# Second query tile of an attention stage: where the softmax denominators are summed

**Profile.** How to read it: one execution, slowest core, us unless ns; L and a number is a source line. 1 busy time by engine, 2 the same in 40 slices (tenths; PEclk the granted TensorE clock), 3 DMA queues, 4 the chain that set the end, 5 groups by cost and what they waited for, 6 DMA issues and landing times.

```text
span 3230.6 us, 47494 instructions; the slowest of 8 cores (3212.7 to 3230.6 us)
## 1 busy us (share of the span) xinstructions
PE 3105.3 (96%) x15407; PEld 1486.3 (46%) x15407; DVE 1477.9 (46%) x2468; ACT 934.6 (29%) x1511; POOL 948.2 (29%) x960
## 2 busy tenths in 40 slices
PE   5899999899999999999999999997999999999997
PEld 3455555444444444444444444443444444444444
DVE  4232423663666356656665565536332232233226
ACT  3122212564443244343434434121101000100113
POOL 1144220210001455565665566243200000000006
PEclk8999999999999999999999999999999999999999
DMA  9486627553106554454444544547444444444343
GB/s 198 122 177 131 153 61 126 122 143 89 53 34 231 145 109 97 101 108 103 108 103 95 104 103 85 120 122 262 130 77 73 74 77 79 79 78 75 73 88 118
DMA packets 104383, 357.64 MB, mean 111 GB/s; under 512 B 9680, under 2 KB 61008, under 8 KB 72784
## 3 DMA queue, kind: packets, MB, share of 16 engines
q0 software_dynamic: 22992, 163.62, 28.9%
q1 hardware_dynamic: 74240, 161.61, 16.6%
q10 hardware_dynamic: 6912, 29.36, 2.6%
HBM read 474.06 MB, written 52.49 MB: 163 GB/s over the span
## 4 chain that ended last, share of the span: by engine, by line
PE 88%; DMA 6%; DVE 2%; issue 2%; ACT 1%; POOL 1%; SPq 0%; ACTq 0%; DVEq 0%; POOLq 0%
PE ps L1083 27%; PE ps L1101 26%; PE ps L797 11%; PE ps L769 6%; PE ps L861 3%; PE ps L806 3%; PE ps L849 3%; PE ps L972 3%; PE ps L975 3%; DMA xq<-x_ext 2%; DMA wring<-w_out_b 1%; DMA Vs<-vst 1%; PE ps L1118 1%; PE ps L869 1%; DMA KV<-Vs 1%
## 5 line engine op out<-in xcount | busy, mean ns | idle before, releaser
L1083 PE MATMUL ps<-h2T,wring 128*128 128x512 bf16 x4096 | 926.7, 380 | 1.2 <-DVE X L1771 1.2
L1101 PE MATMUL ps<-aT,wringb 128*128 128x512 bf16 x3840 | 866.9, 379 | 0.0
L1083 PEld LDWEIGHTS ps<-h2T,wring 128*128 128x128 bf16 x4096 | 400.7, 98 | 477.0 <-issue 4.7
L1101 PEld LDWEIGHTS ps<-aT,wringb 128*128 128x128 bf16 x3840 | 375.0, 98 | 444.1 <-issue 0.4
L2031 POOL TENSOR_TENSOR accm<-accm,Pm 128x512 f32<-128x512 f32 (+3 forms) x416 | 435.4, 1047 | 208.6 <-ACT Pm L1268 184.9
L797 PE MATMUL ps<-hT,W 128*128 128x512 bf16 x2048 | 481.3, 381 | 0.0
L1867 DVE TENSOR_TENSOR X<-X,ps 128x512 f32<-128x512 f32 x480 | 323.0, 685 | 295.7 <-PE ps L1101 295.7
L1268 ACT ACTIVATE Pm<-Tm,NEGF 128x512 bf16<-128x512 f32 x448 | 302.7, 676 | 494.3 <-DVE Tm L1569 268.4
L1569 DVE SCALAR_TENSOR_TENSOR Tm<-ps,Fm 128x512 f32<-128x512 f32 x448 | 283.3, 633 | 295.1 <-PE ps L849 262.6
L1395 ACT ACTIVATE aT<-ps 128x512 bf16<-128x512 f32 x256 | 152.2, 595 | 853.3 <-DVE ps L1862 852.9
L1862 DVE SCALAR_TENSOR_TENSOR ps<-ps,R 128x512 f32<-128x512 f32 x256 | 178.8, 698 | 443.3 <-PE ps L1083 442.2
(11 more groups left out here) (186 smaller groups left out, 2304.1 us busy)
## 6 DMA issues: line engine op xcount, KB each, us to landing
wring<-w_ff POOLq DMA_DIRECT2D x64, 1024.0 KB, 8.4
wringb<-w_ff POOLq DMA_DIRECT2D x63, 1024.0 KB, 8.4
wring<-w_out_b SPq DMA_DIRECT2D x32, 1024.0 KB, 5.8
xq<-x_ext SPq DMA_DIRECT2D x16, 1024.0 KB, 14.5
xq<-x_own SPq DMA_DIRECT2D x16, 1024.0 KB, 10.1
X<-x_own SPq DMA_DIRECT2D x16, 1024.0 KB, 15.9
KVm<-KTs SPq DMA_DIRECT2D x56, 256.0 KB, 4.1
KVm<-Vs SPq DMA_DIRECT2D x56, 256.0 KB, 4.9
```

The source lines that it names most:

```text
L1083: ins = e.matmul(ps[PS_FF[m_f1(p, fg, n) % 3]][:], lhsT=wring[piece % 3][:, c, j * 128:(j + 1) * 128], rhs=h2T[hf][:, c, :], start=(c == 0 ...
L1101: ins = e.matmul(ps[PS_FF[m % 3]][:], lhsT=wring2[piece % 3][:, c, j * 128:(j + 1) * 128], rhs=aT[:, hf, c, :], start=(c == 0), stop=(c == 7))
```

**Old kernel.**

- runs: 3232.25 us median (3232.1 lowest)
- profiled execution, its own time: 3232.21 us
- span of its slowest core (all cores 3212.7 to 3230.6): 3230.6 us
- TensorE busy: 3105.3 us (96%)
- VectorE / ScalarE / GpSimd busy: 1477.9 / 934.6 / 948.2 us
- 620 to 640 us: TensorE / VectorE / ScalarE / GpSimd busy of 20 us: 17.65 / 14.07 / 11.39 / 2.11
- 640 to 660 us: the same: 17.35 / 14.04 / 11.66 / 3.38
- 700 to 720 us: the same: 19.68 / 12.46 / 12.75 / 5.34

**Task.**

```python
s = jnp.einsum('bqhd,bkhd->bhqk', qi, k) * scale
s = s + Fq[..., :, None] - F[:, :, None, :]
s = jnp.where(causal[None, None], s, -jnp.inf)
p = jax.nn.softmax(s, axis=-1)          # exp(s) / sum over keys of exp(s)
return jnp.einsum('bqhk,bkhd->bqhd', p.astype(v.dtype), v)
# x is (4, 4096, 2048) float32, 8 heads of 128
```

**Change tried.** The units of q = 1 (8 heads) have 8 unmasked items, all 512 columns wide, and 8 masked ones. The 8 unmasked ones are now added up by GpSimd (7 adds) into a buffer of their own, `accq`, split into two bf16 halves `hlq`, and entered by two ones matmuls ahead of the unit's last one; the masked ones keep their ones matmuls, each right after its PV. `exp` waits for GpSimd's add where the buffer's last item was an unmasked one of q = 1. `square` of the unit before goes from item 4 to item 9, behind the split. q = 0, 2 and 3 compute as before.

```diff
+    accq = at(oF + 4 * KB, "accq", [128, 512], F32)
+    hlq = at(oF + 6 * KB, "hlq", [128, 2, 512], BF16)
+    N_ADD = 8
+    sums_to = []
+    for it in items:
+        sums_to.append((sums_to[-1] if sums_to else 0) + (it[0] == 0 or (it[0] == 1 and it[2] >= N_ADD)))
+    N_SUMS = sums_to[-1]
...
-        adds_to.append((adds_to[-1] if adds_to else 0) + (it[0] >= 2 and it[2] > 0))
+        adds_to.append((adds_to[-1] if adds_to else 0) + (it[2] > 0 if it[0] >= 2 else it[0] == 1 and 0 < it[2] < N_ADD))
...
-    def sums_at(n, last):
+    def sums_at(q, n):
+        if q == 1:
+            return (n,) if n >= N_ADD else ()
         ks = {3: (0,), 4: (1, 2), 5: (3, 4), 6: (5, 6)}
...
# TensorE, sum_one
-                if n == 0 and u >= 1:
+                begins = n == (N_ADD if q == 1 else 0)
+                if begins and u >= 1:
                     e.wait_ge(s_lnl, u)
-                e.matmul(ps[PS_M][:, c0:512], lhsT=ones_b[:], rhs=p_buf(i)[:, 0:512 - c0], start=(n == 0), stop=(n == nkb - 1)).then_inc(s_L, 1)
+                if q == 1 and n == nkb - 1:
+                    e.wait_ge(s_hl, u - NH + 1)
+                    e.matmul(ps[PS_M][:], lhsT=ones_b[:], rhs=hlq[:, 0, :], start=False, stop=False)
+                    e.matmul(ps[PS_M][:], lhsT=ones_b[:], rhs=hlq[:, 1, :], start=False, stop=False)
+                e.matmul(ps[PS_M][:, c0:512], lhsT=ones_b[:], rhs=p_buf(i)[:, 0:512 - c0], start=begins, stop=(n == nkb - 1)).then_inc(s_L, 1)
...
# ScalarE, exp
                     if st == 0:
-                        e.wait_ge(s_L, before + 1)
+                        if items[before][0] == 1 and items[before][2] < N_ADD:
+                            e.wait_ge(s_acc, adds_to[before] + (items[before][2] == 0))
+                        else:
+                            e.wait_ge(s_L, sums_to[before])
...
# GpSimd, add
-                a = accm[u % 2]
+                a = accq if q == 1 else accm[u % 2]
+                if n == 1 and q == 1 and u > NH:
+                    e.wait_ge(s_hl, u - NH)
...
# GpSimd, split
-                a, m = accm[u % 2], u - 2 * NH
+                a, hl = (accq, hlq) if u < 2 * NH else (accm[u % 2], hlm)
                 e.wait_ge(s_acc, adds_to[unit_last[u]])
...
+                elif NH < u < 2 * NH:
+                    e.wait_ge(s_L, sums_to[unit_last[u - 1]])
...
# GpSimd, attention_steps
+                    elif u >= NH:
+                        if n < N_ADD:
+                            add(i)
+                        if n == N_ADD:
+                            split(u)
-                    if n == 4 and u > 16 * st:
+                    if n == (N_ADD + 1 if NH <= u < 2 * NH else 4) and u > 16 * st:
                         square(u - 1)
```

More of the change, by code:

```diff
@@ L642, in _ @@
             e.wait_ge(s_PV, first[2])
-            e.wait_ge(s_L, first[2])
+            e.wait_ge(s_L, N_SUMS)
             for dst, src in ((lng_b[:], lng_d[0:1, :].partition_broadcast(128)), (lnb_b[:], lnb_d[0:1, :].partition_broadcast(128)),
@@ L866, in sum_one @@
                 u = unit_of(i)
-                if n == 0 and u >= 1:
+                begins = n == (N_ADD if q == 1 else 0)
+                if begins and u >= 1:
                     e.wait_ge(s_lnl, u)
-                e.matmul(ps[PS_M][:, c0:512], lhsT=ones_b[:], rhs=p_buf(i)[:, 0:512 - c0], start=(n == 0), stop=(n == nkb - 1)).then_inc(s_L, 1)
+                if q == 1 and n == nkb - 1:
[3 more added lines that the diff above has]
+                e.matmul(ps[PS_M][:, c0:512], lhsT=ones_b[:], rhs=p_buf(i)[:, 0:512 - c0], start=begins, stop=(n == nkb - 1)).then_inc(s_L, 1)
             def sums(u):
-                e.wait_ge(s_hl, u - 2 * NH + 1)
+                e.wait_ge(s_hl, u - NH + 1)
                 e.wait_ge(s_lnl, u)
@@ L893, in attention_steps @@
                     if st == 0:
-                        for k in sums_at(n, items[i][3] - 1):
+                        for k in sums_at(items[i][0], n):
                             sum_one(i - n + k)
@@ L1270, in inverse_sums @@
             def inverse_sums(u):
-                e.wait_ge(s_L, unit_last[u] + 1 if u < 2 * NH else first[2] + u - 2 * NH + 1)
+                e.wait_ge(s_L, sums_to[unit_last[u]] if u < 2 * NH else N_SUMS + u - 2 * NH + 1)
                 if u >= 1:
@@ L2033, in split @@
             def split(u):
-                a, m = accm[u % 2], u - 2 * NH
+                a, hl = (accq, hlq) if u < 2 * NH else (accm[u % 2], hlm)
                 e.wait_ge(s_acc, adds_to[unit_last[u]])
[L2037 to L2041, removed]
+                if u > 2 * NH:
+                    e.wait_ge(s_L, N_SUMS + u - 2 * NH)
+                elif NH < u < 2 * NH:
+                    e.wait_ge(s_L, sums_to[unit_last[u - 1]])
+                e.tensor_copy(out=hl[:, 0, :], in_=a[:]).then_inc(s_hl2, 1)
+                e.wait_ge(s_hl2, u - NH + 1)
+                e.tensor_tensor(out=hl[:, 1, :], in0=a[:], in1=hl[:, 0, :], op=ALU.subtract).then_inc(s_hl, 1)
             def square(u):
```

**Forecast.** The prediction took TensorE to bound the stretch: 48 fewer matmuls give 10.9 us, of which waits for P take a fifth to a half, leaving 5 to 9 us. It forecast 3225 us, range 3219 to 3234.

**Effect.** New time over old: 0.9963, so close to no change.

| | before | after |
|---|---|---|
| median of all executions | 3233.38 us | 3219.61 us |
| ratio, 95% interval | | 0.9963 (0.9951 to 0.9974) |
| profiled execution, its own time | 3232.21 us | 3216.16 us |
| spans of its cores | 3212.7 to 3230.6 us | 3199.2 to 3214.2 us |
| GpSimd busy, slowest core | 948.2 us | 1026.5 us |

The ratio is 0.37% less time, about 12 us, with 8 to 16 us inside the interval.

A forecast was written before the change was run, and what follows sets the result against it.

The forecast's parts named there:

- TensorE bounds the stretch, and 48 matmuls leave it: In the changed stretch TensorE sets the pace; 64 ones matmuls go, 16 come, 48 fall away at 0.226 us, 10.9 us in all.
- TensorE, VectorE and ScalarE are level over eight unmasked items: Per head of q = 1 without the sums: TensorE about 7.5 us, VectorE 7.6 us, ScalarE about 7 us.
- a fifth to a half of the gain turns into waits for P: In the unmasked items of q = 1, level engines turn part of the 10.9 us into waits, leaving 5 to 9 us.
- TensorE's 17.5 of 20 us busy from 620 to 660 us: Early in the stretch TensorE waits for the chain through VectorE and ScalarE; from 700 to 720 us it is busy 19.68 of 20.
- GpSimd keeps up: Per head of q = 1, adds, split and squares take 13 us at most against 16 or so; halves ready some four items early.
- The forecast's way to a slower kernel: GpSimd's adds come late, exp waits for a buffer, TensorE loses 2 us a head net: 3248 us; over 2% slower, chance 0.02.
- the deduction for waits: The fifth to a half taken off the 10.9 us gain for waits for P, leaving 5 to 9 us.

**Why the time came out lower than forecast, and which step failed.**

Terms: a head's keys come in 16 blocks of 128, called items, 8 unmasked and then 8 masked. For each item TensorE makes the scores, ScalarE takes their exponential, and TensorE multiplies it by the values (PV). The inverse of a head's denominators is two passes on ScalarE. The halves are the two bf16 parts of GpSimd's sum, which enter by two ones matmuls at the end of each head. The stretch is the time from the first score matmul of q = 1 to its last ones matmul.

**The main cause.** TensorE sets the pace of the stretch in which the Q projections and the second query tile's attention are interleaved, and it had 48 matmuls of 512 columns fewer. They start 0.216 us apart, so 10.4 us went. The stretch became 13.3 us shorter (143.1 to 129.7 us), and the whole kernel about 12 us by the ratio (0.9963, 8 to 16 us). Of the stretch's other 3 us, 2.4 are a wait that was there before: TensorE waited ahead of the PV matmul of item 3, 0.36 us in four heads and more in the others, since ScalarE ran the two passes of the inverse of the head before between two exponentials. In one head, besides, the two added matmuls fell into another wait, 0.4 us. The first wait went because the two added matmuls stand behind the score matmul of item 2 and ahead of that PV: they hold back TensorE by 0.43 us, and not the chain through VectorE and ScalarE, whose exponential of item 3 starts 3.28 us behind that score matmul in those four heads, with them and without them. With the two matmuls moved one item earlier, ahead of that score matmul, the wait was back and the stretch 1.5 us longer. With them left out the wait was back as well, and from the first PV to the last the stretch was no shorter (124.6 us against 124.7), though TensorE had 3.0 us less to do.

**TensorE bounds the stretch, and 48 matmuls leave it: right, with a price a little high.** The forecast priced them at 0.226 us each, 10.9 us, from the mean of a long stage; the starts in this stretch are 0.216 us apart, 10.4 us. The mean granted clock of the stretch was 0.99 in both kernels, the level of 2.4 GHz but for a few microseconds at its start, which lie partly at the lower level (0.59 from 596.3 to 600 us after, 0.68 from 599.7 to 605 us before). The Trainium skill (TensorE: Matmul & The Clock Gate, Back-to-back issue gap) gives about 216 ns for 512 columns as the gap of isolated matmuls and 131 ns for a sustained stream of weight loads and matmuls. This stream has a weight load for each matmul and runs at 216 ns, so here the first figure holds and the measurement decides.

**TensorE, VectorE and ScalarE are level over eight unmasked items, so a fifth to a half of the gain turns into waits for P and 5 to 9 us are left: this is the step that failed.** The forecast put eight unmasked items at 7.5 us on TensorE, 7.6 on VectorE and 7 on ScalarE. After the change, the eight unmasked items of the sixth head stand in the windows view of core 6 as follows, from its first PV to its ninth (busy us and count per engine, granted clock, share and rate of DMA):

```profile
core 6: us, PE busy (x) PEld busy (x) DVE busy (x) ACT busy (x) POOL busy (x), PEclk, DMA share, GB/s
682.70:690.00 7.30, 7.30 (x38) 3.40 (x37) 6.22 (x10) 6.26 (x11) 6.57 (x6) 1.00 0.52 125
```

TensorE is busy in all 7.30 us, VectorE in 6.22 and ScalarE in 6.26. VectorE's sum was too high for two reasons. It counted a scaling by the gain for each head, so 11 instructions, and there are 10: the scalings of the heads of q = 0 come in one batch of eight. And it took each at its drawn length, 0.69 us, while in a row they start 0.60 us apart:

```profile
685.39 0.68 DVE L1540 CAST kst<-ps 128x512 bf16<-128x512 f32 x1
685.99 0.68 DVE L1586 SCALAR_TENSOR_TENSOR Tq<-ps,Fq 128x512 f32<-128x512 f32 x1
686.59 0.68 DVE L1610 TENSOR_TENSOR an<-ps,Lc 128x512 f32<-128x512 f32 x1
```

So TensorE kept the bound with about 1 us to spare. The eight items took 7.2 to 7.6 us in seven of the eight heads, against 8 x (2 + 2.125) x 0.216 = 7.1 us that their matmuls need: waits took at most some tenths of a microsecond a head, not a fifth to a half of the gain. The forecast also read TensorE's 17.5 of 20 us busy from 620 to 660 us as a wait for P that runs through the stretch. Before the change the low share comes from one place, where the norm of the heads of q = 0 is made: VectorE waits 2.1 us for ScalarE's root and then has the batch of eight scalings between the items (windows view before, core 6, same columns):

```profile
635.00:640.00 5.00, 2.84 (x16) 1.10 (x14) 4.33 (x8) 1.36 (x3) 0.00 (x0) 1.00 1.01 179
640.00:645.00 5.00, 3.14 (x13) 0.85 (x11) 5.00 (x10) 2.39 (x4) 0.00 (x0) 1.00 0.63 135
```

It makes the second half of the second head 4.6 us longer than that of other heads before and 4.1 us after, the difference being the 0.4 us above, and the first half of the third head 2.2 and 2.3 us longer. And the wait that did go, ahead of item 3, was not looked for: it needed TensorE's and ScalarE's order around the end of a head, where sums over eight items show nothing. With ScalarE's second pass cut to 8 columns in the kernel before, and nothing moved on TensorE, item 3 followed item 2 by 0.90 us instead of 1.22 in three of those four heads, first PV to last PV fell by 2.4 us, and the kernel took 0.9988 of its time (0.9978 to 0.9998).

**GpSimd keeps up: right, with less in hand than forecast.** It was forecast at 13 us at most a head, and was busy 101.8 / 8 = 12.7 us. In the sixth head the second half of the split ended 11.1 us after the head's first PV, and was wanted at 13.7 us. Over the eight heads of that core it was ready 1.6 to 4.9 us ahead, about two to three items in most, where the forecast had some four. With one add in place of seven the stretch was 129.9 us, the same as with all. The forecast's way to a slower kernel, late adds at 2 us a head and 3248 us in all, did not happen. The Trainium skill (GPSIMD Engine Reference, Specifications) says that GpSimd shares its memory interfaces with VectorE, with contention for instructions in a two-port mode or with two inputs from SBUF. VectorE's operation on the scores reads one input from PSUM and one from SBUF, and took 687 ns beside the adds and 690 ns without them, so this trace agrees.

**The time.** 3225 us was forecast and 3219.6 us measured, 5.4 us less. It lies in the range of 3219 to 3234 us by 0.6 us only, and the deduction for waits, whose ground was wrong, and the gain that was not seen are the difference. That the range held is no support for the step that failed.

**What to carry to other kernels.**

Where an engine is the bound and runs behind others by a fixed lead, look for the one place per unit where an extra task sits in a helper's queue (here the inverse between two exponentials), and put work of the bounding engine there: in seven heads two matmuls behind the last early-issued score matmul cost nothing, and one item earlier they made the stretch 1.5 us longer. When work is moved off the bound, compare the whole stretch with the number of instructions times their spacing; a rest of either sign names a wait that came or went. Before taking a share off a gain because the engines' sums are level, count what each engine does in one unit from its timeline, by the spacing of the starts and not by the drawn length: VectorE's 7.6 us became 6.2 us so. And look where the idle time of a window lies before reading its share as the pace of the whole stretch.

**What the runs showed of the hardware.**

GpSimd adding on full tiles for 102 of 130 us (7 adds of 1158 ns a head, from SBUF to SBUF) did not lengthen an instruction of VectorE whose one input is in PSUM (690 ns without, 687 with) nor ScalarE's (716 ns both). VectorE's instructions of 128x512 with an input in PSUM are drawn 0.68 us long and start 0.60 us apart in a row, so a sum of drawn lengths is too high. An idle time drawn in the timeline of TensorE is too short by the drawn tail of the matmul ahead of it: the wait of 0.36 us between two starts showed as 0.19 us of idle time, and the time in which TensorE was not busy fell by 1.55 us only, while about 3 us of waits went.
